# Tile 9 loaded ahead of a wait, tile 8 cast ahead of own rows, and the own norm summed inside tile 6

## What was changed

The change touches no instruction, only its place. On SP, tile 9's load goes ahead of the wait for `own_full` and of `b_in`. On ScalarE, the first four own scalings go from the end of turn 7 to turn 8, behind x_high(8) and squares(8) and ahead of rows_out(8), and own_high(0) with them. On VectorE, x_low(8) goes from behind own_low(0) to behind unit_low(0), and own_low(1) from behind unit_low(3) to ahead of unit_low(2). On TensorE, `bias_spread` goes from slot 10 (behind the third low product) of tile 5 to slot 7 (behind the last high ones), the own norm from the end of tile 5 to slot 1 of tile 6, and the own spread from slot 4 to slot 5 of tile 6.

```diff
@@ -384,11 +384,12 @@
         for u in range(2, U_GLU):
             load_unit(u)
         load_x(8)
+        load_x(9)
 
         sp.wait_ge(own_full, KD)
         for i in range(2):
             sp.dma_start(b_in[i][:], I["ssm"][:, i]).then_inc(ld_b, 16)
-        for n in range(9, NTILE):
+        for n in range(10, NTILE):
             load_x(n)
 
         sp.wait_ge(sq_mm, 2 * NTILE)
@@ -601,6 +602,9 @@
             if n == 10:
                 for m in range(4):
                     pool_out(m)
+            if n == 8:
+                own_scaled(range(4))
+                own_high(0)
             for r in ROUNDS.get(n - 1, ()):
                 e_copy(r)
             rows_out(n)
@@ -613,9 +617,7 @@
             if n == 7:
                 unit_high(0)
                 unit_high(1)
-                own_scaled(range(4))
             if n == 8:
-                own_high(0)
                 own_scaled(range(4, KD))
                 own_high(1)
                 unit_high(2)
@@ -1096,12 +1098,12 @@
         x_low(7)
         own_normed()
         unit_low(0)
+        x_low(8)
         unit_low(1)
         own_low(0)
-        x_low(8)
+        own_low(1)
         unit_low(2)
         unit_low(3)
-        own_low(1)
         window_start(4, 8)
         dve.wait_ge(tab_ready, 2)
         dve.wait_ge(ld_b, 32)
@@ -1512,16 +1514,14 @@
             if n == 4:
                 between[4] = [(shift_columns,)]
             if n == 5:
-                between[3], between[KD + 2] = [(bias_rows,)], [(bias_spread,)]
+                between[3], between[7] = [(bias_rows,)], [(bias_spread,)]
             if n == 6:
-                between[4] = [(own_spread,)]
+                between[1], between[5] = [(own_norm,)], [(own_spread,)]
             u_tile(n, between)
             if n == 2:
                 shift_sums(range(4))
             if n == 3:
                 shift_sums(range(4, KD))
-            if n == 5:
-                own_norm()
             if n == 9:
                 pool_in()
 
```

## The computation

```
h = modulate(rms_norm(x, g_norm_mix), sh1, sc1)      # sh1, sc1: from silu(c) @ w_ada
z_in = h @ w_in
u, p = z_in[..., :SSM_WIDTH], z_in[..., SSM_WIDTH:]  # 512 and 512 channels
y = gelu(s5_mixer(u, ...))        # diagonal complex recurrence, 32 groups of 16 channels
y_pool = multiscale_pool(p, ...)  # windows 2, 4, 8, 16
```

## The kernel as it stood

| | |
|---|---|
| time, median of 3 runs | 542.54 us (541.99 to 542.83) |
| the profiled execution | 541.91 us |
| its span on the slowest core (core 1) | 540.3 us |
| spans of the 8 cores | 528.0 to 540.3 us |
| TensorE (PE) busy | 472.7 us, 87% of the span, 3510 products |
| VectorE (DVE) busy | 347.2 us, 64% |
| ScalarE (ACT) busy | 218.8 us, 40% |
| GpSimd (POOL) busy | 84.3 us, 16% |
| chain that ended last, by engine | PE 67%, DVE 13%, issue 5%, DMA 5%, SP's queue 4%, ACT 4% |

### One profiled run, no edit

How to read it: one execution, slowest core, us unless ns; L and a number is a source line. 1 busy time by engine, 2 the same in 40 slices (tenths; PEclk the granted TensorE clock), 3 DMA queues, 4 the chain that set the end, 5 groups by cost and what they waited for, 6 DMA issues and landing times.

```text
span 540.3 us, 10309 instructions; the slowest of 8 cores (528.0 to 540.3 us)
## 1 busy us (share of the span) xinstructions
PE 472.7 (87%) x3510; PEld 400.7 (74%) x3510; DVE 347.2 (64%) x731; ACT 218.8 (40%) x363; POOL 84.3 (16%) x85
## 2 busy tenths in 40 slices
PE   3699989569999897497969985799999999999994
PEld 0266747349777883276739775799999999999993
DVE  4877366589689799960300128777878766776753
ACT  1452554731565132113622443453443444444443
POOL 2000000000000698403663670000000000000000
PEclk9879999979999998868888996899999999999995
DMA  8996531221210819537786841187777666665502
GB/s 211 307 333 204 175 118 40 54 86 58 75 44 7 191 47 281 158 60 204 265 235 235 292 136 39 47 273 235 232 266 240 196 195 192 193 179 176 158 2 78
DMA packets 28579, 87.97 MB, mean 163 GB/s; under 512 B 6832, under 2 KB 7984, under 8 KB 28016
## 3 DMA queue, kind: packets, MB, share of 16 engines
q1 hardware_dynamic: 27952, 86.79, 53.0%
q10 hardware_dynamic: 576, 0.52, 0.3%
HBM read 82.98 MB, written 1.05 MB: 155 GB/s over the span
## 4 chain that ended last, share of the span: by engine, by line
PE 67%; DVE 13%; issue 5%; DMA 5%; SPq 4%; ACT 4%; DVEq 1%; ACTq 0%
PE bank L1737 12%; PE bank L1332 10%; PE bank L1334 10%; PE bank L1333 10%; PE bank L1438 4%; SPq L419 4%; PE bank L1439 4%; PE bank L1445 3%; PE bank L1536 3%; PE bank L1342 2%; DMA mod_raw<-w_adr 2%; PE bank L1385 2%; DMA x_raw<-xu 1%; DMA w_raw<-units 1%; PE bank L1413 1%
## 5 line engine op out<-in xcount | busy, mean ns | idle before, releaser
L505 ACT CAST w_h<-w_raw 128x1024 fp32r<-128x1024 f32 x82 | 84.8, 1048 | 67.9 <-PE bank L1334 50.0
L1332 PE MATMUL bank<-h_h,w_h 128*128 128x258 f32 (+1 forms) x352 | 100.3, 285 | 8.6 <-DVE h_l L1276 8.6
L1334 PE MATMUL bank<-h_h,w_l 128*128 128x258 f32 (+1 forms) x352 | 99.7, 283 | 0.0
L1333 PE MATMUL bank<-h_l,w_h 128*128 128x258 f32 (+1 forms) x352 | 99.7, 283 | 0.0
L1020 DVE TENSOR_TENSOR w_l<-w_raw,w_h 128x1024 fp32r<-128x1024 f32 x66 | 79.8, 1222 | 21.0 <-ACT w_h L505 20.9
L1332 PEld LDWEIGHTS bank<-h_h,w_h 128*128 128x128 f32 x352 | 67.4, 191 | 9.4 <-issue 9.4
L1333 PEld LDWEIGHTS bank<-h_l,w_h 128*128 128x128 f32 x352 | 67.5, 192 | 0.0
L1334 PEld LDWEIGHTS bank<-h_h,w_l 128*128 128x128 f32 x352 | 67.2, 191 | 0.0
L1438 PE MATMUL bank<-wu_h,x_h 128*128 128x512 f32 x120 | 52.4, 437 | 10.2 <-ACT x_h L449 10.2
L1737 PE MATMUL bank<-hid_h,w_h 128*128 128x256 f32 x176 | 50.5, 287 | 2.4 <-DVE w_l L1020 2.4
L1737 PE MATMUL bank<-hid_h,w_l 128*128 128x256 f32 x176 | 50.5, 287 | 0.0
(11 more groups left out here) (317 smaller groups left out, 920.3 us busy)
## 6 DMA issues: line engine op xcount, KB each, us to landing
w_raw<-units SPq DMA_DIRECT2D x82, 512.0 KB, 4.8
mod_raw<-w_adr SPq DMA_DIRECT2D x24, 512.0 KB, 10.2
ada<-w_adr SPq DMA_DIRECT2D x16, 512.0 KB, 10.9
x_raw<-xu SPq DMA_DIRECT2D x16, 512.0 KB, 6.1
mod_raw<-w_ada SPq DMA_DIRECT2D x8, 512.0 KB, 5.8
x_own<-xo SPq DMA_DIRECT2D x2, 1120.0 KB, 9.3
wu_raw<-wu SPq DMA_DIRECT2D x4, 512.0 KB, 18.4
it_swapped<-it SPq DMA_DIRECT2D x4, 512.0 KB, 7.3
```

The source lines that it names most:

```text
L505: A.copy(wh[u % NH][:], raw[u % NR][:]).then_inc(ring_hi, 1)
L1332: T.matmul(out, sh, mh, start=first, stop=False)
L1333: T.matmul(out, sh, ml, start=False, stop=False)
L1334: return T.matmul(out, sl, mh, start=False, stop=last)
```

## Measured

The kernel needs nearly the same time, 0.41% less.

In 20 runs of each, taken side by side, the median went from 541.3 to 538.72 us; the ratio is 0.9959, with a 95% interval of 0.9946 to 0.9972. That is 2.2 us faster, where 2.3 was forecast. (The forecast time of 540.2 was reckoned from 542.54, the median of three executions; in the 20 of this comparison the kernel before had 541.3.) The profiled execution of the changed kernel had 534.6 us on its slowest core, core 7, which is 5.7 less than in the profile before. Single executions differ by several us, so the ratio carries the verdict, and the traces tell how. Executions of any kernel that fell into a slower state of the chip are left out of all ratios here.

What follows compares the result with a forecast made beforehand. TensorE was taken as the bound from 120 us, SP's own-rows wait ahead of it. Pool products 2.3 us earlier took the profiled 541.91 to 539.6; plus 0.6 for the median, 540.2 us, range 538.0 to 542.7.

Steps and rivals of the forecast that it cites:

- Bias spread and own norm lose: TensorE around tile 6: moving them starts tile 7 0.24 us later and makes the own spread and own normalised rows 0.65 later.
- Tile 8 and the own rows: Tile 8 starts without waiting, its idle 2.46 and 1.43 us go, and own_full is complete 2.7 us earlier.
- The load takes the tile's wait and brings nothing alone: Tile 9's load leaves SP near 91.7, its high products end 9.7 us earlier, but its low products wait for x_low(9).
- Tile 9's start: On ScalarE x_high(9) ends at 103.8, so TensorE starts tile 9 at 104.0 against 112.99.
- The new wait: Ahead of tile 9's low products TensorE stands 5.9 us for x_low(9), queued behind b_in, ending 8.5 us after in_step(0) starts.
- The landing of b_in: b_in issued at 99.9, in_step(0) 6.8 us later at 106.7; removing the load queued behind it gains nothing.
- The slow clock: After the 5.9 us gap TensorE runs at 1.2 GHz, so tile 9's low products take 1.85 + 1.4 = 3.25 us.
- Rival 1: More comes back, -3.3 to -4.7 us: b_in lands before VectorE asks, or the clock stays at 2.4 GHz; chance 0.17.
- Pool products: Their start on TensorE, core 1, at 118.65 instead of 120.99: -2.3 us, with ends at -1.3 and -4.0.
- The tail that gives back or takes more (2 and 3): Rival 2: end within 1.1 us, 542 us, 0.18 together with rival 4. Rival 3: late core loses more, 544 us, 0.10.
- Rival 4: Tile 9 stays held, as x_high(9) follows own_high(1) and the unit_highs; cast no later than about 104; 0.18 together with rival 2.

Runs made afterwards that it cites:

- f1: Kernel before the change with only the norm's part: bias spread behind the high products, own norm and own spread inside tile 6; ratio 1.0038.
- g2: e4 with the norm's part undone, then tile 6 cast ahead of the own squares and own norm inside tile 6; ratio to the kernel before 0.9838, median 532.88 us.
- g3: g2 with tile 9 cast ahead of two unit_highs on ScalarE, and window start and end, x_low(9) and two u_outs earlier on VectorE; ratio to the kernel before 0.9860.
- e2: Kernel before the change with only tile 9's load put ahead of the wait for the own rows; ratio 1.0021.
- e3: Changed kernel with tile 9's load put back behind b_in; ratio to the kernel before 0.9942.
- e4: Changed kernel with x_low(9) ahead of the wait for b_in on VectorE, and window end and two u_outs ahead of in_step(1); ratio to the kernel before 0.9844.
- f3: e4 with tile 9's load put back behind b_in; ratio to the kernel before 0.9950, 5.7 us slower than e4.
- e1: Changed kernel with own norm, own spread and bias spread put back where they were; ratio to the kernel before 0.9926.
- f4: Changed kernel with tile 10's load held on SP until b_in has landed; ratio to the kernel before 0.9959.
- g4: e1 with 14 unused products on TensorE between tile 9's high and low products; ratio to the kernel before 0.9911.

## Review

### Why the prediction came out as it did

The end was forecast at -2.3 us and measured at -2.2 (0.9959). Its steps, one by one:

- *Bias spread and own norm lose.* The direction is shown on the kernel before: f1 alone is 2.1 us slower. The start of tile 6 came 4.17 us behind the bias spread's old place on core 7, where 4.16 was forecast. But **the cost of this part was mis-sized**: I had 0.24 and 0.65 us (the latter's own terms, 84.52 less 83.81, give 0.71), at the clock's full rate. The own spread came 0.9 to 1.0 us late even on cores with a fast norm, and the norm ran slowly on 21 of the 48 cores of the six kernels that have it behind 2.0 us of idle time (1.7 to 2.1 us), on none of 48 that have it behind 1.75, and on none of the 16 of g2 and g3. One such core was the slowest of the changed kernel's trace, core 7: 0.5 us gained at its pool products, where the mean of all cores gained 3.4 and core 1 gained 5.0. In that execution this cost the end at most 0.6 us, as the next core ended 0.6 before it.
- *Tile 8 and the own rows.* Right: no idle time in tile 8; `own_full` 2.6 us earlier in the mean, 2.7 forecast. The new order on VectorE adds to it: in e2, where that order is the old one, in_step(0) comes 6.2 us behind `own_full` on all 8 cores without waiting for `b_in`; in the new order, where `b_in` has landed by then, it comes 5.3 us behind. No run separates ScalarE's part of the change from VectorE's.
- *The load takes the tile's wait and brings nothing alone.* Right, by e2 and e3. What pays in the change is that `own_full`, and with it in_step(0), comes earlier.
- *Tile 9's start.* It waited 3.1 us for x_high(9), where the forecast's times make it 2.6. That its high products would run at the full rate behind this was taken without a word; on five of the eight cores they didn't. In the changed kernel the next wait took that up.
- *The new wait.* Right in place: x_low(9) behind `b_in`, 8.5 us behind in_step(0). e4 shows what it cost. Its length was forecast at 5.9 us and was 2.0 to 4.9, as `b_in` was earlier and, on those five cores, tile 9's high products ended later.
- *The landing of b_in.* **This term was mis-sized**: 6.8 us were taken from issue to in_step(0), and 5.2 to 6.1 measured, 5.6 in the mean. Two things were wrong in it. It lay between the rows of cores 0 and 1, and core 1 had the latest landing of all eight (7.3 us, mean 5.9). And it was taken as unmoved by the load that the change removes. In e3, with that load put back, in_step(0) comes 0.6 us later than in the changed kernel, and the landing times (5.9, 4.9, 4.0) go with what is queued behind. The Trainium skill (DMA: Bandwidth & Descriptors, Queues, rings and completion order) says that an engine takes descriptors in ring order and also that data descriptors carry no barrier; I had leaned on the first alone. My inference from it, that the removed load is worth nothing, is not what was measured: nearly 1 us for each tile.
- *The slow clock.* Forecast for the low products on all cores, 3.25 us. On four cores they took 3.5 to 3.8, on one 2.6, on three 2.06. Rival 1 had two conditions, an early `b_in` and a clock that stays up; `b_in` had landed before VectorE asked for it on cores 0, 1 and 6, and the clock was up for the low products on 0, 1 and 4.
- *Pool products* at -2.3: they were at -3.4 in the mean. At the state sums -3.0 was left, and at the end the ratio gives -2.2; that difference is within the 1.5 us that the table leaves open, and what makes it is not shown. So the mechanism was right in its places, but the close agreement at the end, with two terms mis-sized in opposite directions, is partly luck.
- *The rivals.* The tail that gives back or takes more (2 and 3) was not seen: the table shows end and state sums moving together, to about 1.5 us. Cores 0 and 1 ended 5.2 us apart in the changed trace, 8.3 before. Whether the loads of these two cores slow each other no run isolates. Rival 4, ScalarE's cast keeping tile 9, came to the 3.1 us named above and no more.

The best version found is g2, or e4 with fewer edits: 532.9 and 533.3 us, 1.6% under the kernel before.

### What to carry to other kernels

Follow what a transfer on the chain feeds to the next wait of the same consumer: here the second operand stood behind another engine's wait, so removing the transfer alone moved an idle time from one place to another, and after x_low(9) was freed the same edit was worth 5.7 us. A step that is put inside a tile hides nothing if the tile's own input is made behind the step's input; turn the order round on the producing engine first (g2). And an engine that is the bound of a stage ceases to be that once the edits have used up the slack of the next one: g3 won 3.1 us at the pool products and waited 3.1 us for VectorE behind them.

### What the runs showed of the hardware

- A transfer of 512 KB queued behind another on the same queue delays that one: landing 4.0, 4.9 and 5.9 us with none, one and two behind it, means of 8 cores with a spread of about 1 us and more between cores.
- Sixteen narrow instructions of the own norm, 1.1 us behind the end of an idle time of 2.0 us, ran at 1.2 GHz on 21 of 48 cores; behind 1.75 us directly, on none of 48, though on one of those the products behind the norm did. Whether the 0.25 us make the difference or the norm's place stays open.
- Tile 9's high products had the slow clock on none of 16 cores after 1.3 and 1.6 us of idle time (g3, e2), on 38 of 64 after 3.1 to 3.2 us (on 18 of them from the first product), and from the first product on all 32 after 5.3 us and more (before, e3, f1, f3).
- Tile 9's low products had it on all 20 cores with 3.98 us or more of idle time ahead of them (changed, e1, e2, f4). Of the 12 with 2.0 to 3.7 us seven ran at full rate, one in part and four slowly; the first eight had the slow clock only from the middle of the high products, the four from the tile's first product.
- Filling an idle time of 4 us with unused products brought the full rate to the low products of all 8 cores (g4), from one of 8 (e1).
